# Eight of the sixteen second-norm transpose tiles issued inside the last pass of phase one

## The chip, the cores and the metric

The kernel runs on the 8 cores of one Trainium2 chip. Each core takes 2048 of the 16384 tokens and runs the same program; the cores do not talk to each other. The metric is the device time in microseconds (us) of the slowest core. PE is the engine for matmuls (TensorE), DVE is VectorE, ACT is ScalarE, POOL is GpSimd and SP is SyncE, which here only starts DMAs.

## The reference

One layer of a streaming encoder. The change concerns the hand-over from the mixer to the feed-forward part, that is the second `rms_norm` below; the rest is shown so that the stages can be told apart.

```python
def reference(x, ...):                      # x: (2, 8192, 1024) float32
    xn  = rms_norm(x, norm1_g)
    z   = xn @ w_in                          # 1024 -> 2048
    y_a = gmlp_spatial_gating(z[..., :1024], ...)    # gelu, LayerNorm, 128x128 block mix
    y_b = conformer_conv_module(z[..., 1024:], ...)  # GLU, 31-tap causal conv, LayerNorm, silu
    h   = x + concat(y_a, y_b) @ w_out       # 1024 -> 1024
    h   = h + swiglu(rms_norm(h, norm2_g), w_gate, w_up, w_down)   # 1024 -> 2816 -> 1024
    return rms_norm(h, final_norm_g)
```

## The kernel before

A core keeps its 2048 tokens as 16 tiles of 128 tokens (`xres`, float32, resident in SBUF), in 4 groups of 4 tiles. All matmuls are bfloat16 with float32 sums.

**Phase one** is the mixer. Its loop over `it` (0 to 4, line 637) overlaps three groups: group `it` is in the gating branch, group `it-1` in the convolution and the output projection, group `it+1` in its first norm. The last pass, `it = 4`, has only group 3 left. It first runs the convolution (`conv_chunk`, L542), which is PE work alone, and then the loop over `j` (0 to 5, line 675), called the tail here. In it, step `j` issues

- `stage_E1(j)` (lines 550 to 562): four float32 transposes on PE (L555), then on DVE the LayerNorm statistics (L505, L506 and the small operations of `rsqrt_dve`, L297 to L314) and the normalisation (L560);
- `stage_E2(j-1)` (lines 564 to 579): four transposes on PE (L568), four scalings and a sigmoid on ACT (L572, L576), a product on DVE (L578);
- `stage_F(j-2)` (lines 581 to 595): the 16 matmuls of the output projection into the PSUM pair `PO` (L586), the residual addition on DVE (L591) and a sum of squares on ACT (L593).

After the loop DVE turns the four sums of squares into `r2`, the factors of the second norm (line 687), and `S.barrier()` (line 690) makes the first instruction of phase two on each engine wait for the last one of phase one on every engine.

**Phase two** is the feed-forward part. It begins with a block over all 16 tiles (lines 722 to 734), called 2a here: DVE scales a tile (`scalar_tensor_tensor`, L724), PE transposes its eight 128 x 128 pieces (L728), ACT copies them out of PSUM (L732) into `hnT`. Then 32 units follow, 8 portions of the hidden width by 4 groups: `gu` does gate and up matmuls (L748) with Silu on ACT (L753) and the product on DVE (L755), and `down` of the unit before does the down matmuls (L778) with the addition on DVE (L782). A unit of the first portion has 32 matmuls in `gu` and 16 in `down`.

The order on each engine is the order in which the code calls `S.op`: `Sched` appends each operation to the list of its engine. It also finds the waits: an operation waits for the last writer of all that it reads or writes, and for the readers of what it writes. A wait holds everything behind it on its engine. Buffers are carved from one SBUF array by a bump allocator, so two names can lie on the same bytes, and the scheduler knows nothing of that unless resources are listed by hand.

Of the kernel before, what the change touches and what calls it, by code (L numbers as in the profile page):

```python
# [183 lines left out]
def build_program():  # L184
# [56 lines left out]
    with outer:  # L241
# [83 lines left out]
        with ph1:  # L325
# [16 lines left out]
            r_wb = [Res(f"wb{i}") for i in range(2)]  # L342
            wout = sb(ph1, "wout", [128, 8, D], BF16)
            r_wout = Res("wout")
            g1row = sb(ph1, "g1row", [128, D], F32)
            r_g1 = Res("g1row")
            xs = sb(ph1, "xs", [128, D], BF16)
# [6 lines left out]
            r_vng = Res("vng")  # L354
            ya = [sb(ph1, f"ya{i}", [128, 512], BF16) for i in range(4)]
            r_ya = [Res(f"ya{i}") for i in range(4)]
            hT = [sb(ph1, f"hT{i}", [128, 4, HALO + 512], BF16) for i in range(2)]
            r_hT = [[Res(f"hT{i}_{k}") for k in range(4)] for i in range(2)]
            r_hTh = [Res(f"hTh{i}") for i in range(2)]
            sig = [sb(ph1, f"sig{i}", [128, 512], F32) for i in range(2)]  # L360
# [264 lines left out]
            for n_ in PORTIONS:  # L625
                offs.append(offs[-1] + n_)

            def load_portion(p, extra=()):
                b = p % 2
                n = PORTIONS[p]  # L630
                f0 = offs[p]
                wr = [r_wb[b]] + list(extra)
                S.dma("pool", wgb[b][:, :, 0:n * 128], wg_v[:, :, f0 * 128:(f0 + n) * 128], f"wb{b}", writes=wr)
                S.dma("pool", wub[b][:, :, 0:n * 128], wu_v[:, :, f0 * 128:(f0 + n) * 128], f"wb{b}", writes=wr)
                S.dma("pool", wdb[b][:, 0:n, :], wd_v[:, f0:f0 + n, :], f"wb{b}", writes=wr)

            for it in range(NG + 1):
                gY = it if it < NG else None
                gZ = it - 1 if it >= 1 else None
                gX = it + 1 if it + 1 < NG else None  # L640
                if gX is not None:
                    x_stats(gX)
                A = (lambda jj: it == 0 and jj % 2 == 1)
                if gY is not None:
                    first = za_mm(gY, 0)
                    if gY == 0:
                        S.dma("pool", wout[:], wout_v, "wout", writes=[r_wout], after=[first])
                    if gY + 2 < NG:
                        load_x(gY + 2, after=[first])
                    gelu_ew(gY, 0)  # L650
                for j in range(4):
                    if gZ is not None:
                        conv_chunk(gZ, j)
                    if it == 0:
                        zb_chunk(0, j)
                    if gX is not None and it > 0:
                        xsT_tile(gX, j)
                    if gY is not None and j < 3:
                        za_mm(gY, j + 1, alt=A(j + 1))
                    if gY is not None:  # L660
                        c_ln_sp(gY, j, alt=A(j))
                    if it == 0 and j < 2:
                        make_dg(2 + j)
                    if gY is not None and j < 3:
                        gelu_ew(gY, j + 1, alt=A(j + 1))
                if it == 0:
                    for j in range(4):
                        xsT_tile(gX, j, alt=(j % 2 == 1))
                if gX is not None:
                    halo_copy(gX)  # L670
                if gY == NG - 1:
                    load_portion(0, extra=[r_winA, r_winB] + r_xsT)
                    S.dma("sp", g2row[:], rows_d[:, D:2 * D], "c5", writes=[r_g2] + r_xsT)
                    load_portion(1, extra=[r_winA, r_winB] + r_xsT)
                for j in range(6):
                    if gZ is not None and j < 4:
                        stage_E1(gZ, j)
                    if gX is not None and j < 4:
                        zb_chunk(gX, j, alt=(gZ is None and j % 2 == 1))
                    if gZ is not None and 1 <= j <= 4:  # L680
                        stage_E2(gZ, j - 1)
                    if gZ is not None and j >= 2:
                        stage_F(gZ, j - 2)
                    if gY is not None and j >= 2:
# [8 lines left out]
        bump["ps"] = 0  # L693
        ph2 = ExitStack()
        with ph2:
            hnT = sb(ph2, "hnT", [128, 8, TOK], BF16)
            r_hnT = [Res(f"hnT{t}") for t in range(NT)]
# [21 lines left out]

            S.dma("sp", g3row[:], rows_d[:, 2 * D:3 * D], "c3", writes=[r_g3])  # L720

            for tt in range(NT):
                hb = tt % 2
                S.op("dve", lambda e, tt=tt, hb=hb: e.scalar_tensor_tensor(  # L724
                    out=hn[hb][:], in0=xres[:, tt, :], scalar=r2[:, tt:tt + 1], in1=g2row[:],
                    op0=ALU.mult, op1=ALU.mult), reads=[r_x[tt], r_r2, r_g2], writes=[r_hn[hb]])
                for dc in range(8):
                    S.op("pe", lambda e, dc=dc, hb=hb: e.transpose(out=P0b2[hb][:, dc * 128:(dc + 1) * 128],  # L728
                                                                   in_=hn[hb][:, dc * 128:(dc + 1) * 128],
                                                                   identity=identb[:]),  # L730
                         reads=[r_hn[hb], r_identb], writes=[r_P02[hb]])
                S.op("act", lambda e, tt=tt, hb=hb: e.copy(  # L732
                    out=hnT[:, :, tt * 128:(tt + 1) * 128],
                    in_=P0b2[hb].rearrange("p (c t) -> p c t", c=8)), reads=[r_P02[hb]], writes=[r_hnT[tt]])

            units = [(p, gi) for p in range(len(PORTIONS)) for gi in range(NG)]
# [2 lines left out]
            def gu(p, gi, ui, fin=None):  # L739
# [3 lines left out]
                for c in range(n):  # L743
                    pg_t, r_pg = PG[c % 2], r_PG[c % 2]
                    pu_t, r_pu = PU[c % 2], r_PU[c % 2]
                    for (wt, pt, r_pt) in ((wgb[b], pg_t, r_pg), (wub[b], pu_t, r_pu)):
                        for dc in range(8):
                            S.op("pe", lambda e, wt=wt, pt=pt, dc=dc, c=c: e.matmul(  # L748
                                pt[:], lhsT=wt[:, dc, c * 128:(c + 1) * 128],
                                rhs=hnT[:, dc, gi * 512:(gi + 1) * 512], start=(dc == 0), stop=(dc == 7)),  # L750
                                 reads=[r_wb[b]] + r_hnT[4 * gi:4 * gi + 4], writes=[r_pt])
                    sl_t, r_sl_t = sl[c % 2], r_sl[c % 2]
                    S.op("act", lambda e, pg_t=pg_t, sl_t=sl_t: e.activation(out=sl_t[:], in_=pg_t[:], func=AF.Silu),  # L753
# [139 lines left out]
```

How the kernel before makes its waits and increments, by code:

```python
            def body(eng, ops=ops, e=e):  # L165
                for o in ops:
                    for key, val in o.waits:
                        eng.wait_ge(sems[key], val)
                    ins = o.fn(eng)
                    if o.is_dma:
                        ins.then_inc(sems["dma:" + o.semkey], 16)
                    elif o.needed:
                        ins.then_inc(sems[e], 1)
                mine = {}
                for o in ops:
                    if o.is_dma:
                        mine[o.semkey] = max(mine.get(o.semkey, 0), o.cum)
                for k, v in mine.items():
                    eng.wait_ge(sems["dma:" + k], self.dma_sems[k][-1][1])
```

## Time and profile before

| what | value |
|---|---|
| median of two runs | 1022.2 us (1015.24 and 1029.15) |
| the profiled execution, its own time | 1015.24 us |
| its span on the slowest core | 1013.7 us |
| spans of the 8 cores | 1011.0 to 1013.7 us |
| mean granted PE clock of the cores | 0.925 to 0.930 |

The span runs from the first to the last instruction of the core in the trace; the 1.5 us to the execution's time lie around it. Times in the rows are microseconds from the span's start. In a timeline row stand the start, the duration, the engine, the line of the code, the operation, output and input, the count, and in brackets how long the engine had been idle before it and what ended that. In a table of windows stand, for each engine, the busy microseconds with the number of instructions, then the granted PE clock (1.00 is 2.4 GHz, 0.50 is 1.2 GHz), the share of the DMA engines and GB/s.

### The profile page before, as it was taken

To read this page: it belongs to the slowest core of one execution; us is meant where nothing else is said; L and a number is where in the kernel's file an instruction comes from. 1 tells how busy PE (TensorE), PEld (TensorE's weight loads), DVE (VectorE), ACT (ScalarE), POOL (GpSimd) and SP (SyncE) were. 2 spreads that over 40 slices of the span, in tenths; PEclk is the share of its full clock that TensorE was granted. 3 is DMA by queue.
4 is the path that set the end of the run, shared out by engine and by line. 5 is a ranking of instruction groups with operands and counts; after the bars stand their busy time and mean duration, and the time that the engine had idled before them with its cause. 6 is when DMAs were issued, how large, how long until landed. Compare 5 with 4: busy or idle time off the path is not lost.

```text
span 1013.7 us, 11521 instructions; the slowest of 8 cores (1011.0 to 1013.7 us)
## 1 busy us (share of the span) xinstructions
PE 821.7 (81%) x3960; PEld 376.7 (37%) x3960; DVE 521.2 (51%) x916; ACT 246.6 (24%) x417; POOL 24.0 (2%) x34
## 2 busy tenths in 40 slices
PE   0376489787978985974799999999999999999880
PEld 0232234343433442432543444444444444444330
DVE  4377437655665566134735553544434444343675
ACT  1431243154325324223610111011010110101440
POOL 0000000000000000000000000000000000000000
PEclk9997599898989997978599999999999999999995
DMA  9980030000000036100000517033060240510224
GB/s 199 197 174 1 0 84 1 1 1 1 1 0 1 1 32 90 25 0 6 17 1 1 66 29 87 8 34 60 0 90 5 32 63 1 70 25 1 84 83 166
DMA packets 28378, 44.00 MB, mean 43 GB/s; under 512 B 896, under 2 KB 17408, under 8 KB 28320
## 3 DMA queue, kind: packets, MB, share of 16 engines
q0 software_dynamic: 22704, 23.59, 17.3%
q1 hardware_dynamic: 5616, 19.67, 6.0%
q8 instruction: 32, 0.52, 0.2%
q14 instruction: 26, 0.21, 0.1%
HBM read 58.46 MB, written 8.39 MB: 66 GB/s over the span
## 4 chain that ended last, share of the span: by engine, by line
PE 60%; DVE 21%; issue 8%; ACT 5%; DMA 4%; DVEq 1%; ACTq 0%; SPq 0%
PE PSALL L748 29%; PE PSALL L778 12%; PE PSALL L447 5%; PE PSALL L542 5%; PE PSALL L586 4%; DVE arena L782 4%; DMA arena<-x 2%; DVE arena L424 2%; PE PSALL L478 2%; DVE arena L591 1%; ACT arena L415 1%; DMA y<-arena 1%; ACT arena L572 1%; DVE arena L505 1%; DVE arena L724 1%
## 5 line engine op out<-in xcount | busy, mean ns | idle before, releaser
L748 PE MATMUL PSALL<-arena 128*128 128x512 bf16 x1408 | 310.4, 380 | 0.0
L748 PEld LDWEIGHTS PSALL<-arena 128*128 128x128 bf16 x1408 | 138.0, 98 | 167.1 <-issue 1.9
L778 PE MATMUL PSALL<-arena 128*128 128x512 bf16 x704 | 166.9, 384 | 16.6 <-DVE arena L782 15.7
L755 DVE TENSOR_TENSOR arena<-arena,PSALL 128x512 bf16<-128x512 f32 x88 | 60.5, 688 | 221.9 <-PE PSALL L748 215.2
L782 DVE TENSOR_TENSOR arena<-arena,PSALL 128x1024 f32<-128x1024 f32 x128 | 154.5, 1220 | 31.9 <-PE PSALL L778 26.8
L753 ACT ACTIVATE arena<-PSALL 128x512 f32<-128x512 f32 x88 | 52.5, 597 | 387.2 <-PE PSALL L748 387.2
L542 PE MATMUL PSALL<-arena 128*128 128x512 bf16 x496 | 109.4, 379 | 0.0
L778 PEld LDWEIGHTS PSALL<-arena 128*128 128x128 bf16 x704 | 65.3, 98 | 113.2 <-issue 46.4
L447 PE MATMUL PSALL<-arena 128*128 128x512 bf16 (+1 forms) x320 | 70.3, 379 | 8.6 <-DVE arena L454 7.4
L586 PE MATMUL PSALL<-arena 128*128 128x512 bf16 x256 | 64.9, 411 | 9.0 <-DVE arena L591 9.0
L542 PEld LDWEIGHTS PSALL<-arena 128*128 128x128 bf16 x496 | 47.7, 97 | 56.8
L478 PE MATMUL PSALL<-arena 128*128 128x512 bf16 x256 | 61.1, 394 | 1.9 <-DMA arena<-w_in 1.9
L428 PE MATMUL PSALL<-arena 128*128 128x128 bf16 (+1 forms) x136 | 13.7, 263 | 53.4 <-DVE arena L424 53.4
L447 PEld LDWEIGHTS PSALL<-arena 128*128 128x128 bf16 x320 | 29.6, 108 | 45.0 <-issue 23.4
L586 PEld LDWEIGHTS PSALL<-arena 128*128 128x128 bf16 x256 | 25.9, 105 | 42.4 <-issue 19.9
L478 PEld LDWEIGHTS PSALL<-arena 128*128 128x128 bf16 x256 | 25.5, 102 | 32.2 <-issue 6.1
L572 ACT ACTIVATE arena<-PSALL,arena 128x128 f32<-128x128 bf16 x64 | 29.2, 456 | 24.5 <-PE PSALL L568 20.0
L521 PE MATMUL PSALL<-arena 128*128 128x128 bf16 x64 | 7.6, 254 | 32.0 <-DVE arena L518 31.8
L428 PEld LDWEIGHTS PSALL<-arena 128*128 128x128 bf16 (+1 forms) x136 | 10.5, 119 | 58.6 <-issue 58.6
L497 ACT ACTIVATE arena<-arena 128x512 f32<-128x512 f32 x32 | 19.6, 630 | 45.3 <-DVE arena L493 45.3
L591 DVE TENSOR_TENSOR arena<-arena,PSALL 128x1024 f32<-128x1024 f32 x16 | 19.5, 1218 | 20.9 <-PE PSALL L586 19.6
L489 ACT ACTIVATE arena<-PSALL 128x512 f32<-128x512 f32 x32 | 17.7, 593 | 44.8 <-DVE arena L526 42.5
(65 smaller groups left out, 532.0 us busy)
## 6 DMA issues: line engine op xcount, KB each, us to landing
arena<-x SPq DMA_DIRECT2D x4, 2048.0 KB, 16.1
y<-arena SPq DMA_DIRECT2D x16, 512.0 KB, 2.8
arena<-w_gate POOLq DMA_DIRECT2D x6, 768.0 KB, 9.7
arena<-w_up POOLq DMA_DIRECT2D x6, 768.0 KB, 9.3
arena<-w_down POOLq DMA_DIRECT2D x6, 768.0 KB, 7.2
arena<-w_in POOLq DMA_DIRECT2D x2, 2048.0 KB, 36.8
arena<-w_out POOLq DMA_DIRECT2D x1, 2048.0 KB, 22.2
arena<-rows SPq DMA_DIRECT2D x3, 512.0 KB, 4.8
```

What stands on the lines that cost most here:

```text
L428: S.op("pe", lambda e, dc=dc: e.transpose(out=Pb[:, dc * 128:dc * 128 + npart], in_=xs[0:npart, dc * 128:(dc + 1) * 128], identity=identb[ ...
L447: S.op("pe", lambda e, pt=pt, c0=c0, dc=dc: e.matmul(pt[:, 0:ncols], lhsT=win[:, dc, c0:c0 + 128], rhs=rhs_fn(dc), start=(dc == 0), stop=( ...
L478: o = S.op("pe", lambda e, half=half, dc=dc: e.matmul(Z[:, half * 512:(half + 1) * 512], lhsT=xsT[:, dc, j * 128:(j + 1) * 128], rhs=win[: ...
L542: S.op("pe", lambda e, tap=tap: e.matmul(pc[:], lhsT=dg[:, k * CW + tap, :], rhs=hT[gb][:, k, 2 + tap:2 + tap + 512], start=(tap == 0), st ...
L572: S.op("act", lambda e, k=k: e.activation(out=tb[:, k, :], in_=P0b[:, 128 * k:128 * k + 128], func=AF.Identity, scale=cpk[:, C_LG + k:C_LG ...
L586: S.op("pe", lambda e, half=half, ec=ec: e.matmul(PO[:, half * 512:(half + 1) * 512], lhsT=(yTa[j][:, ec, :] if ec < 4 else yTb[tbi][:, ec ...
L591: S.op("dve", lambda e: e.tensor_tensor(out=xres[:, t, :], in0=xres[:, t, :], in1=PO[:], op=ALU.add), reads=[r_x[t], r_PO, r_PO2], writes= ...
L748: S.op("pe", lambda e, wt=wt, pt=pt, dc=dc, c=c: e.matmul(pt[:], lhsT=wt[:, dc, c * 128:(c + 1) * 128], rhs=hnT[:, dc, gi * 512:(gi + 1) * ...
L753: S.op("act", lambda e, pg_t=pg_t, sl_t=sl_t: e.activation(out=sl_t[:], in_=pg_t[:], func=AF.Silu), reads=[r_pg], writes=[r_sl_t])
L755: S.op("dve", lambda e, pu_t=pu_t, sl_t=sl_t, c=c: e.tensor_tensor(out=actT[ab][:, c, :], in0=sl_t[:], in1=pu_t[:], op=ALU.mult), reads=[r ...
L778: S.op("pe", lambda e, half=half, c=c, db=db, j=j: e.matmul(PD[db][:, half * 512:(half + 1) * 512], lhsT=actT[ab][:, c, j * 128:(j + 1) * ...
L782: S.op("dve", lambda e, t=t, db=db: e.tensor_tensor(out=xres[:, t, :], in0=xres[:, t, :], in1=PD[db][:], op=ALU.add), reads=[r_x[t], r_PD[ ...
```

## The change

The transposes of tiles 0 to 7 (groups 0 and 1) leave 2a and are issued in the tail, two tiles at the end of each of the steps `j` = 0 to 3. Those of tiles 8 to 15 go behind the first two `gu` units of phase two. The barrier is then followed at once by `gu`. To make room before phase one ends, `hnT` becomes four buffers of one group each; the first two and the scaled tile `hnE` lie on buffers of phase one that are dead by then (`g1row`, `xs`, `gt`, `vng`, `ya`, `hT0`), the other two on `wout`, which is dead after the barrier. `AL` names the resources of the dead buffers. The early tiles use one scaled buffer and one PSUM bank, the late ones two of each, as 2a did. DMAs are neither added nor moved.

```diff
-            hT = [sb(ph1, f"hT{i}", [128, 4, HALO + 512], BF16) for i in range(2)]
+            hT = [sb(ph1, "hT0", [128, 4, HALO + 512], BF16)]
+            off_keep = bump["off"]
+            bump["off"] = off_g1
+            hnTg = [sb(ph1, f"hnTg{i}", [128, 8, 512], BF16) for i in range(2)]
+            hnE = sb(ph1, "hnE", [128, D], BF16)
...
+            def early_2a(tt):
+                AL = [r_g1, r_xs, r_xsTh, r_gtu, r_gtv, r_vng] + r_ya + r_hT[0] + [r_hTh[0]]
+                g, j = tt // 4, tt % 4
+                Pz = ZA[:, 512:1024].bitcast(BF16)
+                S.op("dve", lambda e: e.scalar_tensor_tensor(
+                    out=hnE[:], in0=xres[:, tt, :], scalar=r2[:, tt:tt + 1], in1=g2row[:],
+                    op0=ALU.mult, op1=ALU.mult), reads=[r_x[tt], r_r2, r_g2], writes=[r_hnE] + AL)
+                for dc in range(8):
+                    S.op("pe", lambda e, dc=dc: e.transpose(out=Pz[:, dc * 128:(dc + 1) * 128],
+                                                            in_=hnE[:, dc * 128:(dc + 1) * 128], identity=identb[:]),
+                         reads=[r_hnE, r_identb], writes=[r_ZAh[1]])
+                S.op("act", lambda e: e.copy(out=hnTg[g][:, :, j * 128:(j + 1) * 128],
+                                             in_=Pz.rearrange("p (c t) -> p c t", c=8)),
+                     reads=[r_ZAh[1]], writes=[r_hnT[tt]] + AL)
...
                     if gY is not None and j >= 2:
                         c_yaT(gY, j - 2)
+                    if it == NG and j < 4:
+                        early_2a(2 * j)
+                        early_2a(2 * j + 1)
...
-            for tt in range(NT):
+            def late_2a(tt):
                 hb = tt % 2
...
             for ui, (p, gi) in enumerate(units):
                 gu(p, gi, ui, fin=pending)
                 pending = None
+                if p == 0 and gi + 2 < NG:
+                    for tt in range(4 * (gi + 2), 4 * (gi + 2) + 4):
+                        late_2a(tt)
                 if ui > 0:
```

The order on PE in the tail, before, from the first `stage_E1` to the first `stage_F` (L555 is E1, L568 is E2, L586 is F):

```order
L555 MATMUL PSALL<-arena 128x128 x2
L555 MATMUL PSALL<-arena 128x128 [waits s_act] x2
L555 MATMUL PSALL<-arena 128x128 x4
L568 MATMUL PSALL<-arena 128x128 [waits s_dve]
L568 MATMUL PSALL<-arena 128x128 x3
L555 MATMUL PSALL<-arena 128x128 x4
L568 MATMUL PSALL<-arena 128x128 [waits s_dve,s_act]
L568 MATMUL PSALL<-arena 128x128 x3
L586 MATMUL PSALL<-arena 128x512 [waits s_dve]
```

The order on PE at the same place in the changed kernel, whose lines are numbered anew (L566 is E1, L579 is E2, L597 is F, L647 the early transposes), from the first E1 to the first E2 and F:

```order
L566 MATMUL PSALL<-arena 128x128 x2
L566 MATMUL PSALL<-arena 128x128 [waits s_act] x2
L647 MATMUL PSALL<-arena 128x128 [waits s_dve]
L647 MATMUL PSALL<-arena 128x128 x7
L647 MATMUL PSALL<-arena 128x128 [waits s_dve,s_act]
L647 MATMUL PSALL<-arena 128x128 x7
L566 MATMUL PSALL<-arena 128x128 x4
L579 MATMUL PSALL<-arena 128x128 x4
L647 MATMUL PSALL<-arena 128x128 [waits s_dve,s_act]
L647 MATMUL PSALL<-arena 128x128 x7
L647 MATMUL PSALL<-arena 128x128 [waits s_dve,s_act]
L647 MATMUL PSALL<-arena 128x128 x7
```

Two tiles now stand between one E1 and the next, each headed by a wait for DVE, the second also by one for ACT. E1(1) stood directly behind E1(0) before and now stands behind both tiles.

The order on DVE in the changed kernel, at the end of step 2 and the start of step 3 of the tail (L571 normalises in E1, L589 is the product of E2, L602 the addition of F, L643 scales an early tile, L516 begins the statistics of the next E1):

```order
L571 TENSOR_SCALAR arena<-PSALL,arena 128x512 [waits s_dve]
L589 TENSOR_TENSOR arena<-arena 128x512 [waits s_act]
L602 TENSOR_TENSOR arena<-arena,PSALL 128x1024 [waits s_pe]
L643 SCALAR_TENSOR_TENSOR arena<-arena 128x1024
L643 SCALAR_TENSOR_TENSOR arena<-arena 128x1024 [waits s_dve,s_pe,s_act]
L516 BN_STATS arena<-PSALL 128x6 [waits s_pe]
```

The first scaling of a pair stands behind the addition of F, which waits for PE; the second waits for PE and ACT, and the statistics stand behind it.

The order on PE behind the barrier in the changed kernel (L780 is `gu`, L760 the late transposes), from the second matmul of the first `gu` unit to the second unit:

```order
L780 MATMUL PSALL<-arena 128x512 x31
L760 MATMUL PSALL<-arena 128x128 [waits s_dve]
L760 MATMUL PSALL<-arena 128x128 x7
L760 MATMUL PSALL<-arena 128x128 [waits s_dve]
L760 MATMUL PSALL<-arena 128x128 x7
L760 MATMUL PSALL<-arena 128x128 [waits s_dve,s_act]
L760 MATMUL PSALL<-arena 128x128 x7
L760 MATMUL PSALL<-arena 128x128 [waits s_dve,s_act]
L760 MATMUL PSALL<-arena 128x128 x7
L780 MATMUL PSALL<-arena 128x512 x32
```

Four late tiles stand between the first `gu` unit and the second, where before all 16 tiles stood ahead of the first; four more stand behind the second.

## Rows read from the trace of the kernel before

**Rows 1.** The page: its first line and the busy times of two engines.

```profile
span 1013.7 us, 11521 instructions; the slowest of 8 cores (1011.0 to 1013.7 us)
PE 821.7 (81%) x3960; PEld 376.7 (37%) x3960; DVE 521.2 (51%) x916; ACT 246.6 (24%) x417; POOL 24.0 (2%) x34
```

**Rows 2.** Windows: last convolution, tail, block 2a, first two `gu` units.

```profile
430.00:441.00 11.00, 11.00 (x54) 5.00 (x52) 0.00 (x0) 0.69 (x1) 0.00 (x0) 1.00 0.00 0
441.00:479.70 38.70, 20.67 (x97) 9.53 (x95) 20.61 (x60) 14.90 (x29) 0.00 (x0) 0.81 0.00 1
479.70:503.30 23.60, 15.70 (x128) 12.48 (x129) 20.03 (x16) 15.00 (x15) 0.00 (x0) 0.50 0.09 23
503.30:523.40 20.10, 19.03 (x83) 8.07 (x81) 5.92 (x7) 4.68 (x6) 0.00 (x0) 0.93 0.00 1
```

**Rows 3.** Timeline of the tail: E1, E2, F and the last chain.

```profile
441.98 0.74 PE L555 MATMUL PSALL<-arena 128*128 128x128 f32 x5 [0.60 <-ACT arena L546]
442.38 0.70 DVE L505 BATCH_NORM_STATS2 arena<-PSALL 128x6 f32<-128x512 f32 x1 [22.73 <-PE PSALL L555]
...
446.18 0.69 DVE L505 BATCH_NORM_STATS2 arena<-PSALL 128x6 f32<-128x512 f32 x1
...
446.79 1.06 PE L555 MATMUL PSALL<-arena 128*128 128x128 f32 x4
...
450.02 0.69 DVE L578 TENSOR_TENSOR arena<-arena 128x512 bf16<-128x512 f32 x1
...
450.30 0.59 PE L568 MATMUL PSALL<-arena 128*128 128x128 bf16 x4 [2.46 <-DVE arena L560]
...
450.86 5.67 PE L586 MATMUL PSALL<-arena 128*128 128x512 bf16 x16
...
469.89 3.61 PE L586 MATMUL PSALL<-arena 128*128 128x512 bf16 x16 [2.33 <-DVE arena L591]
...
473.61 1.22 DVE L591 TENSOR_TENSOR arena<-arena,PSALL 128x1024 f32<-128x1024 f32 x1 [3.87 <-PE PSALL L586]
...
478.99 0.16 DVE L314 SCALAR_TENSOR_TENSOR arena<-arena 128x4 f32<-128x4 f32 x1
```

**Rows 4.** Timeline of 2a and the start of `gu` and `down`.

```profile
479.75 2.48 DVE L724 SCALAR_TENSOR_TENSOR arena<-arena 128x1024 bf16<-128x1024 f32 x2 [0.60 <-DVE arena L314]
...
490.56 1.01 PE L728 MATMUL PSALL<-arena 128*128 128x128 bf16 x8 [0.45 <-DVE arena L724]
...
491.67 1.01 ACT L732 COPY arena<-PSALL 128x1024 bf16<-128x1024 bf16 x1 [0.44 <-PE PSALL L728]
...
503.34 15.43 PE L748 MATMUL PSALL<-arena 128*128 128x512 bf16 x64
...
518.60 1.89 PE L778 MATMUL PSALL<-arena 128*128 128x512 bf16 x8
518.94 0.69 DVE L755 TENSOR_TENSOR arena<-arena,PSALL 128x512 bf16<-128x512 f32 x1 [2.84 <-PE PSALL L748]
```

**Rows 5.** The chain that ended last: two pieces, start, length, what.

```profile
489.03 1.29 DVE arena L724
...
523.61 6.91 PE PSALL L748 x32
```

**Rows 6.** Windows of 1 us in the tail, PE alone: busy, count, clock, DMA.

```profile
444.00:445.00 1.00, 0.00 (x0) 0.91 0.00 0
...
454.00:455.00 1.00, 1.00 (x4) 0.50 0.02 8
455.00:456.00 1.00, 1.00 (x6) 0.97 0.00 0
...
472.00:473.00 1.00, 1.00 (x6) 1.00 0.00 0
```

**Rows 7.** Timeline, F blocks of the passes before: fastest and slowest slow-starting one.

```profile
223.97 4.81 PE L586 MATMUL PSALL<-arena 128*128 128x512 bf16 x16
...
388.48 6.14 PE L586 MATMUL PSALL<-arena 128*128 128x512 bf16 x16
```

More of the change, by code:

```diff
@@ L344, in build_program @@
             r_wout = Res("wout")
+            off_g1 = bump["off"]
             g1row = sb(ph1, "g1row", [128, D], F32)
@@ L356, in build_program @@
             r_ya = [Res(f"ya{i}") for i in range(4)]
-            hT = [sb(ph1, f"hT{i}", [128, 4, HALO + 512], BF16) for i in range(2)]
+            hT = [sb(ph1, "hT0", [128, 4, HALO + 512], BF16)]
[3 more added lines that the diff above has]
+            hnE = sb(ph1, "hnE", [128, D], BF16)
+            off_early_end = bump["off"]
+            assert off_early_end <= off_keep, (off_early_end, off_keep)
+            bump["off"] = off_keep
+            r_hnT = [Res(f"hnT{t}") for t in range(NT)]
+            r_hnE = Res("hnE")
+            hT.append(sb(ph1, "hT1", [128, 4, HALO + 512], BF16))
             r_hT = [[Res(f"hT{i}_{k}") for k in range(4)] for i in range(2)]
@@ L695, in build_program @@
         with ph2:
-            hnT = sb(ph2, "hnT", [128, 8, TOK], BF16)
-            r_hnT = [Res(f"hnT{t}") for t in range(NT)]
+            assert bump["off"] + 16384 == off_g1, (bump["off"], off_g1)
+            hnTg.append(sb(ph2, "hnTg2", [128, 8, 512], BF16))
+            hnTg.append(sb(ph2, "hnTg3", [128, 8, 512], BF16))
+            bump["off"] = off_early_end
             g3row = sb(ph2, "g3row", [128, D], F32)
@@ L720, in build_program @@
             S.dma("sp", g3row[:], rows_d[:, 2 * D:3 * D], "c3", writes=[r_g3])
-            for tt in range(NT):
+            def late_2a(tt):
                 hb = tt % 2
-                S.op("dve", lambda e, tt=tt, hb=hb: e.scalar_tensor_tensor(
+                g, j = tt // 4, tt % 4
+                S.op("dve", lambda e: e.scalar_tensor_tensor(
                     out=hn[hb][:], in0=xres[:, tt, :], scalar=r2[:, tt:tt + 1], in1=g2row[:],
@@ L727, in build_program @@
                 for dc in range(8):
-                    S.op("pe", lambda e, dc=dc, hb=hb: e.transpose(out=P0b2[hb][:, dc * 128:(dc + 1) * 128],
-                                                                   in_=hn[hb][:, dc * 128:(dc + 1) * 128],
-                                                                   identity=identb[:]),
+                    S.op("pe", lambda e, dc=dc: e.transpose(out=P0b2[hb][:, dc * 128:(dc + 1) * 128],
+                                                            in_=hn[hb][:, dc * 128:(dc + 1) * 128],
+                                                            identity=identb[:]),
                          reads=[r_hn[hb], r_identb], writes=[r_P02[hb]])
-                S.op("act", lambda e, tt=tt, hb=hb: e.copy(
-                    out=hnT[:, :, tt * 128:(tt + 1) * 128],
+                S.op("act", lambda e: e.copy(
+                    out=hnTg[g][:, :, j * 128:(j + 1) * 128],
                     in_=P0b2[hb].rearrange("p (c t) -> p c t", c=8)), reads=[r_P02[hb]], writes=[r_hnT[tt]])
@@ L749, in gu @@
                                 pt[:], lhsT=wt[:, dc, c * 128:(c + 1) * 128],
-                                rhs=hnT[:, dc, gi * 512:(gi + 1) * 512], start=(dc == 0), stop=(dc == 7)),
+                                rhs=hnTg[gi][:, dc, :], start=(dc == 0), stop=(dc == 7)),
                                  reads=[r_wb[b]] + r_hnT[4 * gi:4 * gi + 4], writes=[r_pt])
```

## The prediction

> **What bounds the kernel now.** I read the page first: PE is busy for 81% of the span, DVE for 51%, ACT for 24% [rows 1]. That share is an average, so the windows come next, cut where the change works [rows 2]. In the last convolution PE never stops and DVE does nothing. In the tail (38.7 us) no engine is busy for more than 20.7 us: it is a chain that passes from engine to engine. In 2a (23.6 us) DVE is busy for 20.0 us, so DVE sets its pace, 16 tiles at about 1.3 us of scaling each, while PE has 15.7 us of transposes at 1.2 GHz (0.50). Behind it PE is busy almost throughout again. The timeline then shows the chain of the tail. the row at 441.98 holds the last transpose of E1(0) and all four of E1(1), through by 442.7; DVE takes 442.38 to 446.26 for one tile's statistics and normalisation (the next begin at 446.18); F(0) ends at 456.5, the last addition starts at 473.61, the last small operation ends at 479.15 [rows 3]. So the question is whether the idle time in the tail can hold eight tiles, or whether the tiles lengthen the chain.
>
> **Pieces.** From the timelines: scaling one tile 1.28 on average (20.03 for 16) [rows 2]; from its end to the first transpose 0.25 (490.56 against 489.03 + 1.29) [rows 4, 5]; eight transposes 1.01 at 1.2 GHz; 0.09 to the copy; copy 1.01 [rows 4]; ACT to DVE I take as 0.10, like the other hand-overs. For F: addition 1.22, begun 0.1 after the matmuls [rows 3].
>
> **Early tiles: added to the tail.** A pair is a round trip that nothing shortens: `hnE` is one buffer, the PSUM bank is one, and the second scaling waits for the first copy, since both list the dead buffers as written. On the path: 1.28 + 0.25 + 1.01 + 0.09 + 1.01 + 0.10 (first tile until the second may start) + 1.28 + 0.25 + 1.01 (until PE is free) = 6.3 us. PE takes its instructions in order, so E1(j+1), E2(j) and F(j-1) queue behind the pair; the statistics of E1(j+1) queue behind it on DVE as well. On ACT the copies stand behind the square of F, which runs beside the scaling. Walking through the steps:
>
> - Step 0: statistics end at 446.3; pair; PE free at 452.6. In the kernel before, E1(1)'s transposes were through at 442.7.
> - Step 1: E1(1) 1.06 at 1.2 GHz, then 3.9 of statistics, 0.7 for the product of E2(0), and the pair: 464.6. E2's transposes lie beside the statistics.
> - Step 2: E1 and E2 transposes 1.6, F(0), addition 1.3, pair. F took 3.61 at 2.4 GHz and 5.67 where it began at 1.2 GHz [rows 3]; other slow starts took 4.81 to 6.14 [rows 7]. I take 5.4, between these. 464.6 + 1.6 + 5.4 + 1.3 + 6.3 = 479.2.
> - Step 3: the same 14.6 with F(1): 493.8.
> - Steps 4 and 5: E2(3) 0.6, F(2) 5.4, addition 1.3, 0.25, F(3) 3.6 (PE pauses for only 1.6 before it): 504.9. From there the end is as before: 0.1, then 473.61 to 479.15, that is 5.5. End 510.5.
>
> Against 479.15 the tail grows by **+31.3**. Of this the four pairs are 25.2; the rest is work that ran side by side and now runs in turn, and F at the lower clock.
>
> **Why F is slow.** PE ran out of work at 442.7, and its clock was 0.91 from 444 to 445 and 0.50 at 454; it came back at 455, inside F(0), after matmuls without a pause since 450.3 [rows 3, 6]. Between two F blocks PE will have only two bursts of 1 us in some 7.6 us. The transposes of 2a, busy for two thirds, left the clock at 0.50 throughout [rows 2], so I expect the early ones not to lift it. The Trainium skill, page "TensorE: Matmul & The Clock Gate", section "HAM oscillation — how this bites in real kernels", speaks against the change: matmul bursts separated by waits can each start throttled. The tail's rows agree for F(0) (5.67 us) and disagree for F(3) (3.61 us after a pause of 2.33 us). If that rule holds for the three F blocks behind pairs, they cost 5.4 us more than three blocks at 3.61; if not, the tail has none of that.
>
> **Start of phase two: 2a removed, late tiles added.** Before, from 479.15 to the first `down` matmul at 518.60 it was 39.4 us [rows 3, 4]: 0.6 of waits, 23.6 of 2a, 64 matmuls in 15.3. After:
>
> - The waits of the barrier 0.6. They now stand on PE.
> - First `gu`, 32 matmuls: 6.9 at 2.4 GHz [rows 5], plus 1.8 for starting slow (the mean of 5.67, 4.81 and 6.14 is 5.54, against 3.61, some 1.9; the 64 matmuls in rows 4 lost 15.43 - 2 x 6.91 = 1.6): 8.7.
> - Four late tiles. The last product (0.69) waits for the last up matmul, and the scalings stand behind it on DVE: 0.1 + 0.7 + 4 x 1.28 + 0.25 + 1.01 = 7.2, in which PE only transposes. Two buffers let scaling and copying overlap here, as in 2a.
> - Second `gu` 8.7, four late tiles 7.2, and 1.8 for the slow start of `down`.
>
> That is 34.2, so **-5.2**. `down` of unit 0 needs only products made before, and the copies of the last tiles release its PSUM in time (1.0 for the copy, against 0.9 to 1.8 for the first tile's matmuls). No trace of before shows a Copy between two Silus. If it reloaded ACT's function table, the load would lie beside PE's waits for DVE; I take 0 and at most 1.3 per group.
>
> Buffers, addresses and the four `hnT` pieces change no instruction. DMA issues stand where they stood on SP and POOL; `g2row` and the first two weight portions are issued in the pass before (lines 671 to 674). I take nothing for them.
>
> **Sum.** +31.3 - 5.2 = +26.1. On the profiled execution's 1015.24 that is 1041. The median of the two runs, 1022.2, lies 7 above this execution, and the other run 14; the same scatter has to fit in the range. Bounds: with PE at 2.4 GHz throughout the tail and the late groups, each F behind a pair is 1.8 shorter (5.4), the pairs 1.0 each (4.0), the other transposes 1.8 in all: +20; the start of phase two becomes 0.6 + 6.9 + 6.7 + 6.9 + 6.7 = 27.8, so -11.6; sum +8. With every block at its slowest, F 6.14 four times (+4.7) and 2.5 for each slow start: +36 and -3; sum +33. The forecast's own range is 1034 to 1047.
>
> **The rivals.**
>
> *The clock stays up* (+8, 1024). For it: the clock was 0.97 at 455 and still 1.00 at 472 [rows 6], across pauses such as the 2.33 ahead of F(3) [rows 3]. Against it: a pair leaves two waits of nearly 3 us with a short burst between.
>
> *The idle time absorbs the early tiles* (faster side). In the tail DVE is idle for 18.1 us and needs 10.3 for eight scalings, ACT for 23.8 and needs 8.1, PE for 18.0 and needs 8.1 [rows 2]. If the tiles slid into these gaps, the tail would keep its 38.7 us, only the -5.2 would remain: 1010. It decides if E1(j+1) and F are not held while a pair is in flight. Against it stand the two orders: on PE both are behind the pair, on DVE the statistics too. With half of the tiles absorbed it would be 1015 + 15.7 - 5.2 = 1026.
>
> *The gate takes all* (+33, 1048). All F blocks and all restarts at their slowest. [...]
>
> **How the numbers follow.** Forecast 0.70, clock up 0.12, absorbed 0.06 (half of it in part), gate 0.12. Two per cent of the time before, 20.3 us, is about what a measurement of this kernel can tell from no change; the border lies at 1035.5. The forecast lies above it in some 85% of its cases, the gate always: slower 0.71. The clock rival, the absorbed one and the rest of the forecast are within 2%: 0.27. Faster by over 2% would need more than the whole of 2a back: 0.02. The range reaches from the clock rival's upper part to the gate's time with the scatter between runs: 1026 to 1054.
>
> **What would show it.** In the changed kernel's timeline: a wait of about 2.9 us ahead of each group of early transposes, named DVE; scalings of a pair some 3.7 us apart; the barrier near 510; the first `gu` matmul at about 511; two stretches of about 7 us with only transposes behind the first two `gu` units; a clock of 0.50 over most of the tail. I am wrong if F(0) to F(2) each take 3.6, if E1(1) is through before 448, or if the tail ends before 500.

## The result and the profile after

The change made the kernel slower: 1055.8 us (median) against 1025.9 for the kernel before measured beside it, with a ratio of 1.0333 over the fast executions of both (95% interval 1.0279 to 1.0388; the two medians, which take in the slow ones, give 1.029). Two repeats further down gave 1.0233 (1.0113 to 1.0354) and 1.0215 (1.0197 to 1.0234). In the profiled execution two of the eight cores stood at a granted clock of 0.81 for some 100 us, well ahead of the changed place. So cores are compared below whose mean clock is 0.92 or more, a condition that all eight cores of the kernel before met.

The view of the cores of the changed kernel shows it:

```profile
core 0: 1031.3 us, clock 0.926
...
core 4: 1031.7 us, clock 0.923
core 5: 1030.8 us, clock 0.922
core 6: 1047.8 us, clock 0.901
core 7: 1044.3 us, clock 0.903
```

The six cores 0 to 5 have a median span of 1032.3 us, 20.7 above the 1011.6 of the kernel before (median of its eight). The prediction's sum was +26.1. All further rows of the changed kernel are of core 4, whose counterpart the rows of before are. Windows, cut at the last convolution, the tail and the start of phase two as far as the first `down` matmul:

```profile
412.60:439.50 26.90, 26.90 (x129) 12.14 (x127) 3.10 (x13) 3.68 (x6) 0.00 (x0) 1.00 0.00 1
439.50:506.80 67.30, 31.80 (x161) 17.50 (x159) 30.81 (x68) 23.13 (x37) 0.00 (x0) 0.71 0.00 0
506.80:538.40 31.60, 22.81 (x128) 11.47 (x128) 12.32 (x12) 10.76 (x12) 0.00 (x0) 0.82 0.06 17
```

The convolution is untouched. The tail has grown from 38.7 to 67.3 us, by 28.6. PE's busy time in it rose by 11.1 (from 20.7 to 31.8), DVE's by 10.2 (from 20.6 to 30.8), ACT's by 8.2 (from 14.9 to 23.1) [rows 2]: the tail grew by nearly the sum of the three, which is what work done in turn would give, and the mean clock in it went from 0.81 to 0.71.

The timeline of the tail shows a pair of early tiles (0 and 1), then the pair behind F(0) (4 and 5). Lines are those of the changed file: L643 scales, L647 transposes, L650 copies, L566 is E1, L597 F, L602 the addition of F, L604 its square.

```profile
444.76 1.27 DVE L643 SCALAR_TENSOR_TENSOR arena<-arena 128x1024 bf16<-128x1024 f32 x1
446.18 1.01 PE L647 MATMUL PSALL<-arena 128*128 128x128 bf16 x8 [5.33 <-DVE arena L643]
447.34 1.01 ACT L650 COPY arena<-PSALL 128x1024 bf16<-128x1024 bf16 x1 [6.93 <-PE PSALL L647]
448.46 1.28 DVE L643 SCALAR_TENSOR_TENSOR arena<-arena 128x1024 bf16<-128x1024 f32 x1 [2.43 <-ACT arena L650]
450.01 1.01 PE L647 MATMUL PSALL<-arena 128*128 128x128 bf16 x8 [2.81 <-DVE arena L643]
450.81 1.06 PE L566 MATMUL PSALL<-arena 128*128 128x128 f32 x4
...
463.79 5.34 PE L597 MATMUL PSALL<-arena 128*128 128x512 bf16 x16
469.25 1.22 DVE L602 TENSOR_TENSOR arena<-arena,PSALL 128x1024 f32<-128x1024 f32 x1 [0.92 <-PE PSALL L597]
470.39 1.28 DVE L643 SCALAR_TENSOR_TENSOR arena<-arena 128x1024 bf16<-128x1024 f32 x1
...
471.92 0.61 PE L647 MATMUL PSALL<-arena 128*128 128x128 bf16 x8 [2.78 <-ACT arena L604]
...
473.79 1.28 DVE L643 SCALAR_TENSOR_TENSOR arena<-arena 128x1024 bf16<-128x1024 f32 x1 [2.12 <-ACT arena L650]
475.33 1.01 PE L647 MATMUL PSALL<-arena 128*128 128x128 bf16 x8 [2.80 <-DVE arena L643]
```

Read it from bracket to bracket. The second scaling waits 2.43 us for ACT's copy, PE then waits 2.81 us for that scaling, and E1(1), which was through at 442.7 in the kernel before [rows 3], starts at 450.81. F(0) takes 5.34, and of the other three F blocks only the last is fast:

```profile
477.41 5.36 PE L597 MATMUL PSALL<-arena 128*128 128x512 bf16 x16
...
490.19 5.79 PE L597 MATMUL PSALL<-arena 128*128 128x512 bf16 x16
497.46 3.61 PE L597 MATMUL PSALL<-arena 128*128 128x512 bf16 x16 [1.47 <-DVE arena L602]
```

(The bracket at 471.92 names ACT's square; that tile's scaling on DVE had just ended too, and it is what the transposes read.)

Behind the barrier the timeline shows PE's two `gu` units and the start of `down` (L780 is `gu`, L810 `down`); the gaps between them are the two late groups:

```profile
507.94 8.89 PE L780 MATMUL PSALL<-arena 128*128 128x512 bf16 x32 [6.87 <-issue]
...
523.53 7.95 PE L780 MATMUL PSALL<-arena 128*128 128x512 bf16 x32
...
538.45 4.67 PE L810 MATMUL PSALL<-arena 128*128 128x512 bf16 x12
```

For all kernels below, two lengths are taken from the timelines: A, from the first matmul of the last convolution to the end of DVE's last small operation, and B, from there to the first `down` matmul. The span is the median of the cores with a clock of 0.92 or more. The rows of the other kernels are of such a core (core 4 in e1 and e6, 2 in e3 and e4, 3 in e5 and e7, 1 in e9).

| kernel | A | B | A + B | span |
|---|---|---|---|---|
| before | 65.1 | 39.4 | 104.5 | 1011.6 |
| the change | 94.1 | 31.7 | 125.8 | 1032.3 |
| e1, early tiles alone | 94.1 | 28.0 | 122.1 | 1028.2 |
| e2, late tiles alone | 65.1 | 43.7 | 108.8 | 1015.9 |
| e3, no wait for the copy | 87.5 | 31.5 | 119.0 | 1027.9 |
| e4, two buffers | 81.5 | 30.9 | 112.4 | 1019.3 |
| e5, PE kept busy | 88.4 | 30.9 | 119.3 | 1028.8 |
| e6, early tiles in the convolution | 69.8 | 31.0 | 100.7 | 1008.2 |
| e7, e6 with scalings ahead | 69.8 | 24.0 | 93.8 | 999.6 |
| e9, in the convolution, one buffer | 84.2 | 31.5 | 115.7 | 1022.5 |

So the change costs 29.0 in the tail and gets 7.7 back behind the barrier.

### The profile page after: what moved, and what is told of

It reads as the page before. It is cut to its first block, busy times and chain, and to the rows that moved or that the text cites. A ratio compares the mean times of both kernels' runs of the same rounds, so it can differ in the third digit from the quotient of the medians.

```text
span 1047.8 us, 11431 instructions; the slowest of 8 cores (1030.8 to 1047.8 us)
## 1 busy us (share of the span) xinstructions
PE 837.6 (80%) x3885; PEld 382.8 (37%) x3960; DVE 521.5 (50%) x916; ACT 246.9 (24%) x417; POOL 24.0 (2%) x34
## 4 chain that ended last, share of the span: by engine, by line
PE 65%; DVE 19%; issue 7%; ACT 4%; DMA 3%; DVEq 1%; ACTq 0%; SPq 0%
PE PSALL L780 28%; PE PSALL L810 11%; PE PSALL L553 7%; PE PSALL L597 6%; PE PSALL L458 6%; DVE arena L814 4%; PE PSALL L489 4%; DMA arena<-x 2%; DVE arena L435 2%; DVE arena L602 1%; DMA y<-arena 1%; PE PSALL L439 1%; DVE arena L832 1%; DVE arena L420 1%; DVE arena L516 1%
## 5 line engine op out<-in xcount | busy, mean ns | idle before, releaser
L780 PE MATMUL PSALL<-arena 128*128 128x512 bf16 x1384 | 310.0, 381 | 8.3 <-issue 7.1
L780 PEld LDWEIGHTS PSALL<-arena 128*128 128x128 bf16 x1408 | 138.3, 98 | 175.1 <-issue 10.9
L810 PE MATMUL PSALL<-arena 128*128 128x512 bf16 x686 | 165.1, 384 | 17.3 <-DVE arena L814 15.5
L785 ACT ACTIVATE arena<-PSALL 128x512 f32<-128x512 f32 x88 | 52.5, 597 | 384.6 <-PE PSALL L780 384.6
L553 PE MATMUL PSALL<-arena 128*128 128x512 bf16 x484 | 114.2, 393 | 0.7
L810 PEld LDWEIGHTS PSALL<-arena 128*128 128x128 bf16 x704 | 65.1, 98 | 112.3 <-issue 45.9
L458 PE MATMUL PSALL<-arena 128*128 128x512 bf16 (+1 forms) x310 | 73.7, 398 | 9.7 <-DVE arena L465 7.2
L597 PE MATMUL PSALL<-arena 128*128 128x512 bf16 x249 | 71.4, 448 | 6.6 <-DVE arena L602 6.0
L553 PEld LDWEIGHTS PSALL<-arena 128*128 128x128 bf16 x496 | 49.1, 100 | 61.0 <-issue 18.2
L489 PE MATMUL PSALL<-arena 128*128 128x512 bf16 x252 | 65.4, 416 | 2.9 <-DMA arena<-w_in 2.7
L458 PEld LDWEIGHTS PSALL<-arena 128*128 128x128 bf16 x320 | 30.6, 112 | 48.5 <-issue 39.2
L597 PEld LDWEIGHTS PSALL<-arena 128*128 128x128 bf16 x256 | 28.1, 113 | 43.9 <-issue 29.1
L489 PEld LDWEIGHTS PSALL<-arena 128*128 128x128 bf16 x256 | 26.7, 106 | 36.1 <-issue 17.3
L602 DVE TENSOR_TENSOR arena<-arena,PSALL 128x1024 f32<-128x1024 f32 x16 | 19.5, 1219 | 26.3 <-PE PSALL L597 23.2
L439 PEld LDWEIGHTS PSALL<-arena 128*128 128x128 bf16 (+1 forms) x136 | 11.1, 122 | 55.3 <-issue 55.3
L465 DVE TENSOR_TENSOR arena<-PSALL,arena 128x512 bf16<-128x512 f32 (+1 forms) x20 | 11.8, 589 | 35.8 <-ACT arena L463 34.3
## 6 DMA issues: line engine op xcount, KB each, us to landing
arena<-w_in POOLq DMA_DIRECT2D x2, 2048.0 KB, 38.3
```

The lines of the kernel that those rows point to most:

```text
L439: S.op("pe", lambda e, dc=dc: e.transpose(out=Pb[:, dc * 128:dc * 128 + npart], in_=xs[0:npart, dc * 128:(dc + 1) * 128], identity=identb[ ...
L458: S.op("pe", lambda e, pt=pt, c0=c0, dc=dc: e.matmul(pt[:, 0:ncols], lhsT=win[:, dc, c0:c0 + 128], rhs=rhs_fn(dc), start=(dc == 0), stop=( ...
L489: o = S.op("pe", lambda e, half=half, dc=dc: e.matmul(Z[:, half * 512:(half + 1) * 512], lhsT=xsT[:, dc, j * 128:(j + 1) * 128], rhs=win[: ...
L553: S.op("pe", lambda e, tap=tap: e.matmul(pc[:], lhsT=dg[:, k * CW + tap, :], rhs=hT[gb][:, k, 2 + tap:2 + tap + 512], start=(tap == 0), st ...
L597: S.op("pe", lambda e, half=half, ec=ec: e.matmul(PO[:, half * 512:(half + 1) * 512], lhsT=(yTa[j][:, ec, :] if ec < 4 else yTb[tbi][:, ec ...
L602: S.op("dve", lambda e: e.tensor_tensor(out=xres[:, t, :], in0=xres[:, t, :], in1=PO[:], op=ALU.add), reads=[r_x[t], r_PO, r_PO2], writes= ...
```

## The experiments

**e1: early tiles alone.** Tiles 8 to 15 go back into a block behind the barrier.

```diff
-                if p == 0 and gi + 2 < NG:
-                    for tt in range(4 * (gi + 2), 4 * (gi + 2) + 4):
-                        late_2a(tt)
+            for tt in range(8, NT):
+                late_2a(tt)
```

> The early tiles 0 to 7 stay in the tail; tiles 8 to 15 stand in one block right behind the barrier, as in the kernel before, and not behind the first two gu units. Spans are compared on cores whose granted clock is 0.92 or more, since the profile of the change has two cores that lost 14 us in a convolution ahead of the changed place; such cores read 1011.6 before and 1032.3 with the change (medians). My theory: the round trips in the tail cost 29, a block of eight tiles costs half of 23.6 and gives 11 to 12 back, so some 1029 to 1030, 2 to 4 under the change. Rival, that the late tiles behind gu are the cheaper place: 1035 or more.

Measured: 1032.6 us, ratio 1.0158 (1.0139 to 1.0176), span 1028.2, a little under the 1029 to 1030 expected. A is that of the change to within 0.1; B is 28.0, 3.7 shorter than with the late tiles behind `gu`: 2.2 of it lie in the 64 `gu` matmuls (14.6 in one piece against 8.89 and 7.95 in two), 1.5 in the barrier's wait and the eight tiles (13.4 against 14.9). PE's last transposes of the block and the start of `down` (the tail ends at 508.65):

```profile
521.02 1.01 PE L760 MATMUL PSALL<-arena 128*128 128x128 bf16 x8 [0.18 <-DVE arena L756]
...
536.63 1.89 PE L813 MATMUL PSALL<-arena 128*128 128x512 bf16 x8
```

The rival is out: the late place is the dearer one.

**e2: late tiles alone.** The tail is as before; tiles 0 to 7 stand in a block behind the barrier.

```diff
-                    if it == NG and j < 4:
-                        early_2a(2 * j)
-                        early_2a(2 * j + 1)
...
+            for tt in range(8):
+                late_2a(tt)
```

> No early tiles: tiles 0 to 7 in a block behind the barrier, tiles 8 to 15 behind the first two gu units as in the change. My theory, that nearly all of the loss is in the tail: 1013 to 1016 on cores with full clock (before 1011.6), within 0.5% of the kernel before. Rival, that the interrupted gu units and their slow restarts carry the loss: 1022 or more.

Measured: 1019.3 us, ratio 1.0028 (1.0018 to 1.0037), span 1015.9. A is back at 65.1, so the whole 29.0 comes from the early tiles. B is 4.3 longer than before: putting half of 2a behind the first two `gu` units loses.

**e3: no wait for the copy.** The dead buffers are listed by the first scaling only.

```diff
-                AL = [r_g1, ... , r_vng] + r_ya + r_hT[0] + [r_hTh[0]]
+                AL = [r_g1, ... , r_vng] + r_ya + r_hT[0] + [r_hTh[0]] if tt == 0 else []
...
-                     reads=[r_ZAh[1]], writes=[r_hnT[tt]] + AL)
+                     reads=[r_ZAh[1]], writes=[r_hnT[tt]])
```

> The change, with the dead buffers listed as written by the first early scaling alone, so the second scaling of a pair waits only for PE's transposes of the first and no longer for ACT's copy. One buffer and one PSUM bank stay. Theory of the round trip: 1.1 us (copy and hand-over) less per pair, 4 to 5 in all: 1027 to 1029 on cores with full clock. Rival, that the copy wait is off the path (DVE or the PSUM bank sets it): 1032 as the change.

Measured: 1029.9 us, ratio 1.0129 (1.0113 to 1.0145), span 1027.9. DVE's and PE's rows of its first pair in the timeline:

```profile
447.44 1.28 DVE L643 SCALAR_TENSOR_TENSOR arena<-arena 128x1024 bf16<-128x1024 f32 x1
...
450.00 1.28 DVE L643 SCALAR_TENSOR_TENSOR arena<-arena 128x1024 bf16<-128x1024 f32 x1 [1.28 <-PE PSALL L647]
...
451.54 1.01 PE L647 MATMUL PSALL<-arena 128*128 128x128 bf16 x8 [1.66 <-DVE arena L643]
```

The second scaling starts 2.56 us behind the first instead of 3.70, and waits for PE. The copy wait was on the path. A fell by 6.6, more than the 4.5 of four shorter round trips; the other 2.1 are in the F blocks, which spent less of their time at the lower clock (F(0) to F(2) took 4.80, 3.97 and 5.57 on core 1, against 5.34, 5.36 and 5.79 in the change).

**e4: two buffers.** A second scaled buffer on `sig`, dead in the last pass, and the two PSUM banks of the convolution. As in e3, the dead buffers are listed by the first scaling only.

```diff
-                AL = [r_g1, ... , r_vng] + r_ya + r_hT[0] + [r_hTh[0]]
+                AL = [r_g1, ... , r_vng] + r_ya + r_hT[0] + [r_hTh[0]] + r_sig if tt == 0 else []
...
-                Pz = ZA[:, 512:1024].bitcast(BF16)
+                Pz, r_Pz = PAG[tt % 2].bitcast(BF16), r_PAG[tt % 2]
+                hE, r_hE = hnEs[tt % 2], r_hnEs[tt % 2]
```

> The change with two scaled buffers and two PSUM banks for the early tiles, so both scalings of a pair run back to back: the pair takes 1.28 + 1.28 + 0.25 + 1.01 = 3.8 us instead of 6.3. Theory of the round trip: 10 us less in the tail, 1022 on cores with full clock (1020 to 1025); if PE's shorter waits also keep its clock up, up to 5 less. Rival, that the place in the order behind F (and not the serial pair) carries the loss: 1028 or more.

Measured: span 1019.3, a little under the range expected; its four executions, 1021.3 to 1108.0, give no ratio. DVE's row in the timeline, both scalings of the first pair (L646; L650 are the transposes):

```profile
444.90 2.47 DVE L646 SCALAR_TENSOR_TENSOR arena<-arena 128x1024 bf16<-128x1024 f32 x2
```

PE's rows of the same pair:

```profile
446.32 1.01 PE L650 MATMUL PSALL<-arena 128*128 128x128 bf16 x8 [5.32 <-DVE arena L646]
447.52 1.01 PE L650 MATMUL PSALL<-arena 128*128 128x128 bf16 x8 [0.18 <-DVE arena L646]
```

A is 81.5, 12.6 less than the change: 10 for the pairs, the rest in F (4.46 to 4.77 for F(0) to F(2), against 5.34 to 5.79). Of the 12.6, the copy's wait alone was worth 6.6 (e3), so the second buffer and bank add 6.0. A is still 16.4 above the kernel before: two scalings and the transposes of the second tile remain in line in each of four steps (by the expectation's pieces 3.8 x 4 = 15.2, an estimate).

**e5: PE kept busy.** Matmuls into a free bank ahead of each early tile.

```diff
+                for _ in range({0: 22, 2: 22}.get(tt, 11)):
+                    S.op("pe", lambda e: e.matmul(PAG[0][:], lhsT=identb[:], rhs=dg[:, 0:4, :]...,
+                                                  start=True, stop=True), ...)
```

> The change with extra matmuls, whose result nobody reads, on PE ahead of each early tile's transposes: 22 for tiles 0 and 2, 11 for the others, as long as PE's waits there at 2.4 GHz. They are meant to keep PE's clock up. Theory: the round trips stay, the clock's part goes, that is 5.3 for three F blocks and some 3.5 for transposes, so about 9 less than the change: 1022 to 1025 on cores with full clock. Rival, that the low clock explains the greater part of the 29 us: 1015 or less. Rival, that the clock does not matter because PE waits anyway: 1030 or more.

Measured: ratio 1.018 (1.0085 to 1.0274), span 1028.8. PE's rows around F(1), F(2) and F(3) (L647 are the added matmuls, L652 the early transposes, L597 F):

```profile
475.24 3.62 PE L597 MATMUL PSALL<-arena 128*128 128x512 bf16 x16
478.69 2.54 PE L647 MATMUL PSALL<-arena 128*128 128x512 bf16 x11
482.34 0.61 PE L652 MATMUL PSALL<-arena 128*128 128x128 bf16 x8 [1.11 <-ACT arena L604]
...
486.41 3.62 PE L597 MATMUL PSALL<-arena 128*128 128x512 bf16 x16
492.31 5.30 PE L597 MATMUL PSALL<-arena 128*128 128x512 bf16 x16 [2.29 <-DVE arena L602]
```

The mean clock over the tail rose to 0.95, all early transposes took 0.61 and F(0) to F(2) 3.62. A fell by only 5.7. F(3), ahead of which no matmuls were added, lost the clock on its way (5.30 against 3.61; see the last section), so the lower clock is worth some 5.7 + 1.7 = 7.4 in the change's tail. Not all of that is new: in the kernel before F(0) ran slow as well (5.67 [rows 3] against 3.61, 2.1). So of the 29.0 some 5 are the clock's, and some 24 are waiting and turns. The span lies between the first expectation (1022 to 1025) and the last (1030 or more): the clock counts, by less than the 9 I had put it at, and the rival that it explains most of the 29 is out.

**e6: early tiles in the convolution.** As e4, with the banks of `ZA`, and called behind each `conv_chunk` of the last pass.

```diff
                     if gZ is not None:
                         conv_chunk(gZ, j)
+                    if it == NG:
+                        early_2a(2 * j)
+                        early_2a(2 * j + 1)
```

> The early tiles, with two scaled buffers and two PSUM banks, are issued behind the four convolution chunks of the last pass, where DVE and ACT are idle and PE has matmuls without a wait, instead of in the tail. The late tiles stay behind gu. Theory: the tail is 38.7 us as before, the convolution grows by 64 transposes at 2.4 GHz (4 us, bounds 3.5 to 6), and the start of phase two keeps its gain of 7 to 8: 1007 to 1010 on cores with full clock, some 3 below the kernel before. Rival, that transposes between matmul streams cost waits there as well: 1014 or more.

Measured: 1012.4 us, ratio 0.995 (0.990 to 1.0001, which just takes in no gain), span 1008.2, inside the expectation and 3.4 under the kernel before. A is 4.7 above before: the 64 transposes with their waits lengthen the convolution by 5.0 (2.3 for the first pair, where PE waits 0.47 and 0.59 for the scalings, and 0.9 for each of the other three), and the tail behind it, from E1(0) on, takes 38.0 against 38.3.

**e7: e6 with the scalings ahead.** The four scalings of a late group are issued ahead of the `gu` unit whose end they stood behind, into four buffers.

```diff
+                if p == 0 and gi + 2 < NG:
+                    for tt in range(4 * (gi + 2), 4 * (gi + 2) + 4):
+                        late_scale(tt)
                 gu(p, gi, ui, fin=pending)
...
-                        late_2a(tt)
+                        late_T(tt)
```

> As the kernel with the early tiles in the convolution, and the four scalings of each late group are issued ahead of the gu unit instead of behind it (four scaled buffers), so PE finds them ready. Theory: each late group shrinks from 7 us to some 2.7 (four times 0.6 plus one wait for a copy), and the clock stays up behind it: 8 to 10 less than the kernel without it, 998 to 1002 on cores with full clock, 1.0 to 1.4% under the kernel before. Rival, that the copies out of PSUM set the late groups' pace: 1004 or more.

Measured: 1004.7 us, ratio 0.9892 (0.9825 to 0.9959), span 999.6. PE's rows, from the second convolution chunk to the third and from the first `gu` unit to the second (L555 is the convolution, L650 the early transposes, L788 `gu`, L768 the late transposes, L772 their copies):

```profile
422.61 6.87 PE L555 MATMUL PSALL<-arena 128*128 128x512 bf16 x31
429.31 1.06 PE L650 MATMUL PSALL<-arena 128*128 128x128 bf16 x16
430.20 6.87 PE L555 MATMUL PSALL<-arena 128*128 128x512 bf16 x31
...
484.61 9.10 PE L788 MATMUL PSALL<-arena 128*128 128x512 bf16 x32 [6.86 <-issue]
493.55 1.06 PE L768 MATMUL PSALL<-arena 128*128 128x128 bf16 x16
495.41 0.61 PE L768 MATMUL PSALL<-arena 128*128 128x128 bf16 x8 [0.80 <-ACT arena L772]
496.32 0.61 PE L768 MATMUL PSALL<-arena 128*128 128x128 bf16 x8 [0.31 <-ACT arena L772]
496.76 7.07 PE L788 MATMUL PSALL<-arena 128*128 128x512 bf16 x32
```

Two early tiles cost PE 0.9 us in all between two chunks (429.31 to 430.20), without a wait. A late group takes 3.2 us (493.55 to 496.76) instead of 6.7, limited for 1.1 by the copies, and the second unit runs at full speed. B is 7.0 shorter than in e6. Run again beside the changed kernel's third measurement:

> The fastest version once more, unaltered, for a ratio on the same chip as the changed kernel's: 1002 to 1005 us, 0.985 to 0.991 of the kernel before.

Measured: 1004.4 us, ratio 0.9885 (0.9870 to 0.9900). This is the fastest version tried; it beats both kernels.

**e9: the place without the buffers.** The call of e6, with the body of `early_2a` as the change has it.

> The early tiles as the change has them (one scaled buffer, one PSUM bank, the copy listing the dead buffers), moved behind the four convolution chunks of the last pass; the late tiles as in the change. It parts the place from the buffers. Theory: the first tile of a pair is ready when PE comes, the second costs PE the round trip of 2.8 us and its transposes, so the convolution grows by 4 x (2.8 + 1.1) = 16 in all, the tail is as before, and phase two keeps 7: 1019 to 1023 on cores with full clock. Rival, that only the place matters: 1007 to 1010, as with two buffers.

Measured: ratio 1.0136 (1.0091 to 1.0181), span 1022.5, inside the first expectation. PE's rows of the second pair (L647 are the early transposes, L553 the convolution):

```profile
431.33 0.61 PE L647 MATMUL PSALL<-arena 128*128 128x128 bf16 x8
434.82 0.61 PE L647 MATMUL PSALL<-arena 128*128 128x128 bf16 x8 [2.88 <-DVE arena L643]
435.26 8.55 PE L553 MATMUL PSALL<-arena 128*128 128x512 bf16 x31
```

The first tile is ready, the second costs PE a wait of 2.88, and the convolution behind it takes 8.55 instead of 6.87. A is 14.4 above e6. Place and buffers both matter: in the tail two buffers saved 12.6, in the convolution 14.4; moving the place saved 9.9 with one buffer, 11.7 with two. What is called two buffers here takes in the copy's wait, as in e4.

**c0 and c2: the change again, unaltered.**

> The changed kernel once more, unaltered, beside the kernel before on the same chip. The change's measured 1055.8 us is 21 us above what six of its eight cores took in the profile (1031 to 1034). If that surplus comes from outside the change (two cores at a lower clock in the convolutions ahead of the changed place), a chip without such cores gives 1033 to 1036 here, 1.8 to 2.1% over the kernel before. Rival, that the change itself brings it on: 1049 or more again, with two or more cores at a granted clock near 0.90.

> The changed kernel a third time, unaltered. If the surplus over 1036 us in most of its runs belongs to cores whose clock drops to 0.81 for about 100 us (outside the changed place), and chips differ in how often that happens, a calm chip gives 1033 to 1037 in most runs and a ratio of 1.018 to 1.022. Rival, that the change brings the 0.81 on: 1049 or more in most runs while the kernel before stays under 1020.

Measured: medians 1055.7 and 1057.7, lowest times 1036.7 and 1037.9, ratios 1.0233 (1.0113 to 1.0354) and 1.0215 (1.0197 to 1.0234); the spans of all eight cores in both profiles 1030.2 to 1036.7, and A and B as in the table (94.1 and 31.7). So the instructions of the change are worth about 2.1%. The surplus over that is not settled. All fourteen executions of the first measurement, five of six in c0 and five of seven in c2 had at least one pair of neighbouring cores (0 and 1, 2 and 3, and so on) at a mean clock of 0.915 or less; the kernel before had one in ten of seventeen beside c0 and in two of eleven beside c2. My theory for c2 wanted most runs at 1033 to 1037, yet five of seven took 1055 or more while nine of eleven of the kernel before stayed below 1018: the rival's sign, that the change brings the stretches at 0.81 on. Against it stand e1 and e3, which issue what the change issues up to the tail: none of their eight executions had such a pair, beside two of thirteen of the kernel before. Whether the change favours those stretches is left open; no profile here shows a cause.

## Why the prediction was wrong, and where it was right

The direction, the place of the loss and the mechanism of both terms were right; what comes on top of the two terms from run to run was not. The measured 1055.8 lies 1.8 us above the range's upper end of 1054.

- *Early tiles, +31.3.* Measured 29.0 (A, 94.1 against 65.1). Step by step, each time as a distance from the first statistics (442.38 before, 440.96 after): PE was free of the first pair 0.4 us earlier than worked out, of the second 0.7, and the tail ended 2.4 earlier. The pair itself was as priced: 444.76 to 450.81 is 6.05 until E1(1) could start, against 6.3, since the next transposes overlap the end of the last. In the pairs behind F the first transposes ran at 2.4 GHz (0.61 instead of 1.01), which I had at 1.2.
- *Why F is slow.* F(0) to F(2) took 5.34, 5.36 and 5.79 for the 5.4 assumed, F(3) 3.61 as assumed. Three blocks of four paid for the lower clock, as in the sum. e5 puts the clock's share of the tail at some 7.4, of which some 2 were there before.
- *Start of phase two, -5.2.* Measured -7.7 up to the first `down` matmul. The -5.2 holds 1.8 for the slow start of `down` itself, which lies behind that: up to the third `gu` unit (523.44 before, 544.36 after) it is -6.7. The late groups took 6.7 and 7.0 against 7.2, and the restarts cost less than 1.8 (the second unit's 32 matmuls took 7.95 against 7.07 for a unit in full stride); the waits of the barrier, 1.2 on PE, cost 0.6 more. e1 shows what I had not weighed: the same eight tiles in one block would have given 11.4 back, for the most part because the 64 `gu` matmuls then start slow once and not twice.
- *The sum, +26.1.* 29.0 - 7.7 = 21.3 by A and B, 20.7 by the spans of full-clock cores. The sum was 5 too large.
- *The step that failed: "the same scatter has to fit in the range".* I put the sum on the execution at 1015.24, knew of 14 us between two executions of the kernel before, and let the range end at 1054, 13 above the forecast's 1041. The change's three executions without a pair of cores at a low clock (c0, c2) took 1036.7 to 1038.3, inside the forecast's own 1034 to 1047. The median of 1055.8 is 18 to 19 above them: the surplus was no scatter around the forecast but stood on all fourteen executions, and it was the term that I had too small. That the miss is only 1.8 is partly luck, since the sum was 5 too large. On the profile the metric, the slowest core, came from core 6, 15.5 us above the median of the full-clock cores. Core 6 loses it ahead of the change: its last convolution begins at 428.35, that of core 4 at 412.64, and A is 94.1 on both. The timeline shows where, in convolutions more than 200 us ahead of the tail; what sets those stretches off stays open. One block of 31 matmuls on core 6:

```profile
173.53 8.33 PE L553 MATMUL PSALL<-arena 128*128 128x512 bf16 x31
```

The same block in the timeline of core 4:

```profile
166.92 6.87 PE L553 MATMUL PSALL<-arena 128*128 128x512 bf16 x31
```

- *The rivals.* "The clock stays up" and "absorbed" are out by the rows of the tail. "The gate takes all" is out by F(3). That the idle time of the engines could hold the tiles was true of their sums and false of their order; in the convolution DVE and ACT hold their part in fact, and PE, which has no idle time there, pays 5.0 (e6).

## What to carry to other kernels

Idle time in a chain of small steps is not room: work put into it in program order, on engines that take their instructions in order, added nearly its whole round trip to the chain here (some 24 of the 29.0 for four pairs). Look for a stretch in which one engine has a stream without waits and the others nothing to do, put the side work there, and give it two buffers so that its own round trip does not show. Where a group of side work follows a unit, issue the part that runs on the idle engine ahead of the unit; here that was worth 7 us for two groups. And before a range is put around a median, look at how far the slowest core of each execution lies above the others.

## What was not expected of the hardware

PE's granted clock had a third value beside 1.00 and 0.50: 0.81 on cores 6 and 7 of the changed kernel, while core 4 of the same die stood at 1.00 in the same 20 us. There 31 convolution matmuls took 8.33 us instead of 6.87. One window of core 6, PE alone (busy, count, clock, DMA share, GB/s):

```profile
160.00:180.00 20.00, 19.82 (x88) 0.81 0.00 1
```

The length of a pause did not decide whether the clock held. In e5 F(3) began 2.29 us behind F(2) and took 5.30; in the kernel before it began 2.33 behind F(2) and took 3.61 [rows 3]. Nor did the clock fall in the pause: F(3) of e5 began at 492.31 at 2.4 GHz and fell to 1.2 GHz a good 1 us later, as windows of 1 us of PE alone show:

```profile
492.00:493.00 1.00, 0.69 (x4) 1.00 0.00 0
493.00:494.00 1.00, 1.00 (x5) 0.72 0.00 0
494.00:495.00 1.00, 1.00 (x3) 0.50 0.00 0
```

F(2) in e6 and e7 did the same. It began behind a pause of 1.67 us (e6, core 4), the pause of F(2) in the kernel before was 1.66:

```profile
466.63 5.30 PE L599 MATMUL PSALL<-arena 128*128 128x512 bf16 x16 [1.67 <-DVE arena L604]
```

```profile
463.95 3.61 PE L586 MATMUL PSALL<-arena 128*128 128x512 bf16 x16 [1.66 <-DVE arena L591]
```
